# First column half of the embedding product moved into the routing picks of a two-block kernel, and row turns set into the gate product

## The chip, the core and the metric

The kernel runs on one core of a Trainium2 chip. The metric is the time of one execution on the device, in microseconds (us); the median of the timed runs counts. The core has TensorE (PE, matmuls, with its weight loads shown apart as PEld), VectorE (DVE), ScalarE (ACT), GpSimd (POOL) and SyncE (SP). Here SP issues nearly all DMA transfers and GpSimd a few. Every engine works through its own instructions in order and waits on semaphores (`wait_ge(sem, value)`), which other instructions raise (`then_inc`).

## What is computed

Two blocks follow one another on x of 512 rows and 1024 columns in float32. The first mixes rows, sends each row to two of 32 experts and then adds a gated embedding. The change is in the last step, and it borrows room in the routing of the experts:

```python
def first_block(x, p, g_mix, w_in, ..., g_ple, w_pg, w_ple, g_final):
    ...
        x = x + merged @ w_out[i]
        h = rmsnorm(x, g_ffn[i])
        x = x + hier_moe(h, w_grp[i], w_exp[i], w1[i], w3[i], w2[i])
        h = rmsnorm(x, g_ple[i])
        x = x + jax.nn.sigmoid(h @ w_pg[i]) * (p[i] @ w_ple[i])
    return rmsnorm(x, g_final)

def reference(x, p, ...):
    x = first_block(x, p, ...)
    return second_block(x, ...)
```

`p` has 256 columns, so the embedding product `p @ w_ple` is 512 x 256 by 256 x 1024. It depends on nothing that the kernel computes. `hier_moe` takes for each row the best of 4 groups and the two best experts in it.

## The kernel before

**Splits.** Each float32 operand of a matmul is split into a high part, made by ACT as a rounded copy (`w_hi`, `act_hi`, `pT_hi`), and a low part, the rest, made by DVE (`w_lo`, `act_lo`; helper `rest` and `split_lo`). A product then takes three passes: high by high, high by low, low by high. Weights come in chunks of 512 rows by 512 columns through two staging slots (`w_stage`, for one chunk here `pg_stage`) and two pairs of `w_hi`, `w_lo`. So every weight chunk passes SP, ACT and DVE before PE may read it.

**Banks.** `gb` and `mb` are four PSUM banks each. A product tile is 128 rows by 512 columns, one bank.

**The row of events around the change.** (1) The output product `merged @ w_out` (`g_out`, L3400) with the row statistics: ACT sums squares and takes roots (`root`), DVE scales rows (`scale_rows`, L2222 and L2226), PE turns rows with an identity matrix (`turn_rows`, L3425) for the router. (2) The logits (`logits_of`, L3690) and the picks: DVE runs some twenty short operations on 128x128 and smaller tiles (L2596 to L2618), while PE issues 26 identity matmuls that nobody reads (L3702), then sums ranks (L3706, L3711), issues 7 more of them (L3714) and gathers the rows of the first experts (`first_gather`, L3722). (3) The experts in 16 pairs. SP loads six pieces of 2 MB for a pair into a `ring`, and the first two pieces of the second pair ahead of time into `extra`. (4) After the last experts the embedding product: eight tiles (`embedding_tile`, L3923), two column halves of four row tiles, each six matmuls, since 256 rows of weights are two steps of three passes. ACT copies each tile to `ple_tm` (L1640). The four turns of the gained rows (`turn_rows(2, t)`) lie between the tiles; ACT makes `act_hi` (L1646) and DVE `act_lo` (L2213) from each turned row tile. (5) The gate product `h @ w_pg` (`g_pg`, L3400) in two units of 512 columns, each of two chunks of weight rows. The first unit goes chunk by chunk over the four row tiles. The second (`paired_unit`) takes the tiles in the order of `PAIRED = ((0, 0), (1, 0), (0, 1), (1, 1), ...)`, row tile and chunk, so its second chunk is read from the third tile on. ACT makes sigmoids of the tiles (`gate_rows`, L1673); DVE's `embed` and `final_gain` multiply them by the embedding and add to x (L2821, L2823, L2831, a trio for each row tile).

Between `gained_high` and `gate_rows` ACT also makes `w_hi` of `pg_stage` (L1662), four row squares (L1664), a table load with a trial of one element (L1666) and `w_hi` of the second unit's first chunk (L1291). DVE makes the `w_lo` of each of them, and only after the last trio of the first unit that of the second unit's second chunk (L2198).

## Time and profile before

| | |
|---|---|
| median of 3 timed runs | 1666.09 us (1663.88 to 1666.44) |
| profiled execution, span | 1661.6 us |
| PE busy | 1649.0 us, 99% of the span |
| DVE busy | 1042.9 us, 63% |
| ACT busy | 715.6 us, 43% |
| POOL busy | 109.6 us, 7% |
| DMA | 355.65 MB, mean 214 GB/s |

PE is busy nearly all the time, and its granted clock is at full speed in every slice of the span. Busy says only that an instruction runs: the 26 matmuls of L3702 are busy time too. In the timelines below a row gives start and length in us, the engine, the line, the operation, what it writes and reads, and in brackets how long the engine was idle before it and what it had waited for. A matmul of 128x512 is shown with 0.39 us, but its successor starts 0.227 us after it, since they overlap.

### The profile page before, as it was taken

The numbers are of one execution on the slowest core, as the hardware profiler recorded it, in microseconds if no ns is written. First come the engines' busy times: TensorE is split into PE (matmuls) and PEld (weight loads), VectorE is DVE, ScalarE is ACT, GpSimd is POOL, SyncE is SP. The second block draws the span as 40 slices with busy tenths as digits, with TensorE's granted clock in tenths as the row PEclk, the third lists the DMA queues.
The fourth block names the chain that finished last, engine by engine and source line by source line (L and its number), as shares of the span: only waits on it lengthen the run. The fifth ranks groups of instructions, "written<-read, shape, count | busy, mean of one in ns | idle before, by whom it ended". The sixth has DMA issues, their size and how long they took to land.

```text
span 1661.6 us, 25424 instructions
## 1 busy us (share of the span) xinstructions
PE 1649.0 (99%) x10378; PEld 1246.5 (75%) x10378; DVE 1042.9 (63%) x1371; ACT 715.6 (43%) x906; POOL 109.6 (7%) x168
## 2 busy tenths in 40 slices
PE   9999999999999999999999999999999999999998
PEld 7899998864535545453688877788888889889986
DVE  6989777453243334323668746567675577878887
ACT  6576552411101101111456533344642367757775
POOL 4000100000000000000011022210000001000000
PEclk9999999999999999999999999999999999999999
DMA  7232224958999999999441232123353249667864
GB/s 279 66 114 76 102 81 183 400 208 341 427 428 429 429 428 429 427 429 428 185 177 33 100 102 77 51 77 129 114 179 110 92 146 255 158 182 226 202 144 121
DMA packets 92209, 355.65 MB, mean 214 GB/s; under 512 B 7936, under 2 KB 7952, under 8 KB 79824
## 3 DMA queue, kind: packets, MB, share of 16 engines
q1 hardware_dynamic: 79776, 328.04, 50.8%
q0 software_dynamic: 12336, 26.23, 8.0%
q8 instruction: 71, 1.16, 0.3%
q14 instruction: 26, 0.21, 0.0%
HBM read 347.97 MB, written 6.29 MB: 213 GB/s over the span
## 4 chain that ended last, share of the span: by engine, by line
PE 97%; DVE 1%; DMA 1%; ACT 1%; issue 0%; POOL 0%; ACTq 0%; POOLq 0%; DVEq 0%
PE bank L3400 33%; PE bank L3815 13%; PE bank L4267 9%; PE bank L3563 9%; PE bank L3828 7%; PE bank L4242 6%; PE bank L3722 4%; PE bank L3761 4%; PE bank L3998 2%; PE bank L3425 2%; PE bank L3446 1%; DMA stage<-in_w_ff 1%; PE bank L3923 1%; PE bank L4028 1%; PE bank L4051 1%; PE bank L4098 1%
## 5 line engine op out<-in xcount | busy, mean ns | idle before, releaser
L3815 PE MATMUL bank<-ring,xgT 128*64 128x512 f32 x992 | 216.1, 592 | 0.6 <-ACT xgT L1586 0.6
L3400 PE MATMUL bank<-act_hi,w_hi 128*128 128x512 f32 x544 | 215.3, 396 | 0.0
L3400 PE MATMUL bank<-act_hi,w_lo 128*128 128x512 f32 x544 | 212.0, 390 | 0.0
L3400 PE MATMUL bank<-act_lo,w_hi 128*128 128x512 f32 x544 | 211.8, 389 | 0.0
L3815 PEld LDWEIGHTS bank<-ring,xgT 128*64 128x64 f32 x992 | 71.8, 137 | 141.0 <-issue 140.0
L2198 DVE TENSOR_TENSOR w_lo<-w_stage,w_hi 128x2048 fp32r<-128x2048 f32 x51 | 116.9, 2292 | 66.6 <-ACT w_hi L1291 64.9
L1291 ACT ACTIVATE w_hi<-w_stage 128x2048 fp32r<-128x2048 f32 x50 | 96.0, 1921 | 144.8 <-PE bank L3400 133.4
L4267 PE MATMUL bank<-down,part_hi 128*128 128x512 f32 x448 | 138.2, 390 | 0.2 <-issue 0.2
L3400 PEld LDWEIGHTS bank<-act_hi,w_hi 128*128 128x128 f32 x544 | 102.2, 188 | 23.2 <-issue 2.8
L3400 PEld LDWEIGHTS bank<-act_hi,w_lo 128*128 128x128 f32 x544 | 102.1, 188 | 21.7
L1614 ACT ACTIVATE y_hi_sb<-bank,slot_tables 128x512 fp32r<-128x512 f32 x32 | 22.0, 687 | 222.0 <-PE bank L3828 220.7
L3400 PEld LDWEIGHTS bank<-act_lo,w_hi 128*128 128x128 f32 x544 | 102.2, 188 | 20.3
L3828 PE MATMUL bank<-ring,gatedT 128*64 128x512 f32 x512 | 113.4, 595 | 0.9 <-DVE slot_tables L2727 0.9
L2698 DVE TENSOR_TENSOR gated<-gated,bank 128x512 f32<-128x512 f32 x16 | 11.0, 688 | 161.6 <-PE bank L3815 161.6
L4267 PEld LDWEIGHTS bank<-down,part_hi 128*128 128x128 f32 x448 | 83.8, 188 | 18.3 <-issue 1.0
L3828 PEld LDWEIGHTS bank<-ring,gatedT 128*64 128x64 f32 x512 | 35.3, 137 | 70.5 <-issue 66.8
L4267 PE MATMUL bank<-down,part_lo 128*128 128x512 f32 x224 | 87.2, 389 | 0.0
L2673 DVE TENSOR_TENSOR x_tm<-x_tm,bank 128x512 f32<-128x512 f32 x128 | 78.5, 679 | 0.3 <-PE bank L3761 0.3
L2714 DVE SCALAR_TENSOR_TENSOR y_lo_sb<-bank,slot_tables,y_hi_sb 128x512 fp32r<-128x512 f32 x32 | 23.5, 750 | 70.2 <-ACT y_hi_sb L1614 69.9
L4242 PE MATMUL bank<-act_hi,slot_hi 128*128 128x256 f32 x224 | 63.5, 283 | 0.1
L3563 PE MATMUL bank<-row_hi,slot_hi 128*128 128x256 f32 x224 | 63.5, 284 | 0.0
L4242 PE MATMUL bank<-act_lo,slot_hi 128*128 128x256 f32 x224 | 63.4, 283 | 0.0
(587 smaller groups left out, 3778.8 us busy)
## 6 DMA issues: line engine op xcount, KB each, us to landing
ring<-in_w SPq DMA_DIRECT2D x93, 2048.0 KB, 16.3
w_stage<-in_w_in SPq DMA_DIRECT2D x39, 1024.0 KB, 5.0
w_stage<-in_w_ff SPq DMA_DIRECT2D x19, 1024.0 KB, 5.8
b_sum<-in_w_ff POOLq DMA_DIRECT2D x12, 1024.0 KB, 12.0
w_stage<-in_w_out SPq DMA_DIRECT2D x8, 1024.0 KB, 5.0
b_one<-in_w_ff SPq DMA_DIRECT2D x6, 1024.0 KB, 7.5
stage<-in_w_ff SPq DMA_DIRECT2D x5, 1024.0 KB, 6.2
x_tm<-in_x SPq DMA_DIRECT2D x8, 512.0 KB, 9.3
```

The lines of the kernel that those rows point to most:

```text
L1291: act.activation(w_hi[s][:, 0:ktiles, :], w_stage[s][:, 0:ktiles, :], ACT.Copy)\
L2198: dve.tensor_tensor(w_lo[s][:, 0:ktiles, :], w_stage[s][:, 0:ktiles, :], w_hi[s][:, 0:ktiles, :].bitcast(F32), ALU.subtract).then_inc(w_lo ...
L2673: dve.tensor_tensor(xt, xt, bank[:, :], ALU.add).then_inc(moe_added, 1)
L3400: ins = pe.matmul(banks[j][:, :], left, right, start=(kc == 0 and k == 0 and n_pass == 0), stop=(kc == g.chunks - 1 and k == g.ktiles - 1 ...
L3425: return pe.transpose(dst, src, ident[0:rows, 0:rows])
L3563: ins = pe.matmul(bank_of[:, 256 * f:256 * f + 256], left[:, k, cols], right[:, k, :], start=(n in (0, 1, 3) and f == 0 and k == 0 and n_p ...
L3722: return pe.matmul(bank[:, (k % 2) * 2 * P:(k % 2 + 1) * 2 * P], part[:, t, k * P:(k + 1) * P], sel[:, t, :], start=start, stop=(part is x ...
L3761: ins = pe.matmul(bank[:, :], selT[:, t * P:(t + 1) * P], part[:, half], start=(part is y_hi_sb), stop=(part is y_lo_sb))
L3815: ins = pe.matmul(dst[mine, :], xgT[:, 4 * kh + k, slots], up_weights(2 * w + kh, q, k, ahead), start=(kh == 0 and k == 0), stop=(kh == 1 ...
L3828: return pe.matmul(gb[1 + nh][mine, :], gatedT[:, k, mine], ring[4 + k // 2][:, 4 * q + 2 * (k % 2) + nh, :], start=(k == 0), stop=(k == 3 ...
L4242: ins = pe.matmul(bank[:, 256 * f:256 * f + 256], left[:, k, cols], right[:, k, :], start=(n in (0, 1, 3) and f == 0 and k == 0 and n_pass ...
L4267: ins = pe.matmul(part_bank[h][n][j][:, :], left[:, ka, cols], right[:, k, :], start=(part_first[n] and kc == 0 and k == 0 and n_pass == 0 ...
```

## The change

The embedding product of columns 0 to 511 (tiles 0 to 3) is computed during the picks, in the place of the 26 identity matmuls, in banks gb[0], gb[2], gb[3] and mb[0]. For that GpSimd loads `p` and the left half of `w_ple` (512 KB each) once the next to last chunk of the output product is split. ACT makes their high parts between `root(1)` and `row_high(0)`, DVE the low parts before its first row scale and before the logits. ACT copies the four tiles to `early_out`, SP stores them to a buffer in device memory and reads them back into `ple_tm` before the gate product's second unit is loaded. The load of `extra[0]` moves behind these stores on SP, since it now shares its place in SBUF with the early operands. The second half of the embedding product (tiles 4 to 7) stays where all eight were, with only its half of the weights loaded and split again. The turns of row tiles 2 and 3 move into the first chunk of the gate product, before its tiles 1 and 2.

```diff
+    ple_dram = nc.dram_tensor("embedded_half", [NT, P, D // 2], F32).ap()
...
-        ple_stage = at("ple_stage", 29, [P, PD // P, D])
+        HALF = D // 2
+        early_p = at("early_p", 29, [P, PD // P, T])
+        early_p_lo = at("early_p_lo", 29, [P, PD // P, T], F32R)
+        early_ple = at("early_ple", 31, [P, PD // P, HALF])
+        early_ple_lo = at("early_ple_lo", 31, [P, PD // P, HALF], F32R)
+        early_p_hi = at("early_p_hi", 33, [P, PD // P, T], F32R)
+        early_ple_hi = at("early_ple_hi", 35, [P, PD // P, HALF], F32R)
+        early_out = [at(f"early_out{b}", page, [P, 2, HALF]) for b, page in enumerate((19, F + 48))]
+        ple_stage = at("ple_stage", 29, [P, PD // P, HALF])
...
-        ple_hi = at("ple_hi", 37, [P, PD // P, D], F32R)
-        ple_lo = at("ple_lo", 49, [P, PD // P, D], F32R)
+        ple_hi = at("ple_hi", 37, [P, PD // P, HALF], F32R)
+        ple_lo = at("ple_lo", 49, [P, PD // P, HALF], F32R)
...
+        early_bank = (gb[0], gb[2], gb[3], mb[0])
...
+
+        early_stored = (wsp_masked, ln_sd)
+        EARLY_STORED = 1 + 16
+        ple_back, PLE_BACK = lb_sig, 1 + 16
+        early_in, EARLY_IN = params_in, 16 * 9 + 32
...
-            extra_0 = extra[0][:, :, :].rearrange("p k n -> p (k n)")
-            sp.dma_start(extra_0, half_of(0, 1).rearrange("o p q k n -> p (o q k n)")).then_inc(extra_in, 16)
...
+            for b in range(2):
+                sp.wait_ge(out_act, g_ple.tile0 + 4 + 2 * b + 2)
+                sp.dma_start(ple_dram[2 * b:2 * b + 2].rearrange("t p d -> p t d"), early_out[b][:, :, :])\
+                    .then_inc(early_stored[b], 16)
+            sp.wait_ge(ple_tiles, 4)
+            sp.dma_start(extra[0][:, :, :].rearrange("p k n -> p (k n)"),
+                         half_of(0, 1).rearrange("o p q k n -> p (o q k n)")).then_inc(extra_in, 16)
...
             sp.dma_start(pT[:, :, :], A["p"]).then_inc(p_in, 16)
-            sp.dma_start(ple_stage[:, :, :], A["w_ple"][0].rearrange("(k p) n -> p k n", p=P)).then_inc(p_in, 16)
+            sp.dma_start(ple_stage[:, :, :], A["w_ple"][0][:, HALF:D].rearrange("(k p) n -> p k n", p=P))\
+                .then_inc(p_in, 16)
             for m in range(EXTRA, 6):
...
-            sp.wait_ge(p_lo, 3)
+            sp.wait_ge(p_lo, 5)
             load_chunk(g_pg.chunk0, 0, A["w_pg"][0], slice(0, 512), 0)
...
                 .then_inc(w_loaded[1], 16)
+            for b in range(2):
+                sp.wait_ge(early_stored[b], EARLY_STORED)
+            sp.dma_start(ple_tm[:, :, 0:HALF], ple_dram.rearrange("t p d -> p t d")).then_inc(ple_back, 16)
             load_unit(g_pg, 1, A["w_pg"][0], 512)
...
+            pool.wait_ge(w_lo_done, split_count(g_out.chunk1 - 1))
+            pool.dma_start(early_p[:, :, :], A["p"]).then_inc(early_in, 16)
+            pool.dma_start(early_ple[:, :, :], A["w_ple"][0][:, 0:HALF].rearrange("(k p) n -> p k n", p=P))\
+                .then_inc(early_in, 16)
+
             pool.wait_ge(n_sd, rows_count(2, NT - 1))
...
             root(1)
+            act.wait_ge(early_in, EARLY_IN)
+            act.activation(early_p_hi[:, :, :], early_p[:, :, :], ACT.Copy).then_inc(p_hi, 1)
+            act.activation(early_ple_hi[:, :, :], early_ple[:, :, :], ACT.Copy).then_inc(p_hi, 1)
             row_high(0)
...
             row_high(3)
+            for j in range(4):
+                act.wait_ge(ple_tiles, j + 1)
+                act.activation(early_out[j // 2][:, j % 2, :], early_bank[j][:, :], ACT.Copy).then_inc(out_act, 1)
             act.wait_ge(r_shift, 1)
...
                         act.wait_ge(valued, NT if r is None else r * NT + NT)
+                    if first and r is None:
+                        act.wait_ge(early_stored[1], EARLY_STORED)
                     for b in range(2):
...
             split_hi(g_pg.chunk0, 0)
-            for i in range(4):
+            for i in range(4, 7):
                 embedding_out(i)
             gained_high(0)
-            embedding_out(4)
-            gained_high(1)
-            embedding_out(5)
-            embedding_out(6)
-            gained_high(2)
             embedding_out(7)
-            gained_high(3)
+            for t in range(1, NT):
+                gained_high(t)
...
             output_row(1, 4)
+            dve.wait_ge(p_hi, 1)
+            rest(early_p_lo[:, :, :], early_p[:, :, :], early_p_hi[:, :, :]).then_inc(p_lo, 1)
             dve.wait_ge(pe_tiles, (g_out.chunk0 + 2) * 4 + 6)
...
             row_low(2)
+            dve.wait_ge(p_hi, 2)
+            rest(early_ple_lo[:, :, :], early_ple[:, :, :], early_ple_hi[:, :, :]).then_inc(p_lo, 1)
             dve.wait_ge(logits_done, 1)
...
+                if r is None:
+                    dve.wait_ge(early_stored[0], EARLY_STORED)
                 for n in range(2 * NT):
...
-                    dve.wait_ge(p_hi, 3)
+                    dve.wait_ge(p_hi, 5)
                     for b in range(2):
...
                 half = slice(u * 512, (u + 1) * 512)
+                if u == j == 0:
+                    dve.wait_ge(ple_back, PLE_BACK)
                 dve.wait_ge(out_act, g_pg.tile0 + 4 + 4 * u + j + 1)
...
-            for _ in range(26):
-                pe.matmul(gb[0][:, 0:P], ident[:, :], ident[:, :], start=True, stop=True, skip_group_check=True)
+            def embedding(bank, j, left_hi, left_lo, right_hi, right_lo):
+
+                cols = slice(j * P, (j + 1) * P)
+                for k in range(PD // P):
+                    for n, (left, right) in enumerate(((left_hi, right_hi), (left_hi, right_lo), (left_lo, right_hi))):
+                        yield pe.matmul(bank[:, :], left[:, k, cols], right[:, k, :], start=(k == 0 and n == 0),
+                                        stop=(k == PD // P - 1 and n == 2))
+
+            pe.wait_ge(out_dve, g_out.tile1 + 4)
+            pe.wait_ge(p_lo, 2)
+            for j in range(4):
+                for ins in embedding(early_bank[j], j, early_p_hi, early_p_lo, early_ple_hi, early_ple_lo):
+                    pass
+                ins.then_inc(ple_tiles, 1)
             pe.wait_ge(picked, 1)
...
+            pe.wait_ge(out_act, g_ple.tile0 + 4 + 4)
...
-                        pe.wait_ge(p_lo, 2)
+                        pe.wait_ge(p_lo, 4)
...
-                u, j = divmod(i, 4)
-                if u:
-                    pe.wait_ge(out_act, g_ple.tile0 + 4 + j + 1)
-                else:
-                    pe.wait_ge(moe_added, 8 * (PAIRS - 1) + bank_added[j])
-                cols, half = slice(j * P, (j + 1) * P), slice(u * 512, (u + 1) * 512)
-                for k in range(PD // P):
-                    for n, (left, right) in enumerate(((pT_hi, ple_hi), (pT_hi, ple_lo), (pT_lo, ple_hi))):
-                        ins = pe.matmul(gb[j][:, :], left[:, k, cols], right[:, k, half], start=(k == 0 and n == 0),
-                                        stop=(k == PD // P - 1 and n == 2))
-
-                        if i == AHEAD and k == n == 0:
-                            ins.then_inc(ple_tiles, AHEAD)
-                if i >= AHEAD:
+                j = i - 4
+                pe.wait_ge(moe_added, 8 * (PAIRS - 1) + bank_added[j])
+                for n, ins in enumerate(embedding(gb[j], j, pT_hi, pT_lo, ple_hi, ple_lo)):
+
+                    if i == 4 + AHEAD and n == 0:
+                        ins.then_inc(ple_tiles, AHEAD)
+                if i >= 4 + AHEAD:
...
-            pe.wait_ge(p_lo, 3)
-            for i in range(AHEAD):
+            pe.wait_ge(p_lo, 5)
+            for i in range(4, 4 + AHEAD):
...
-                for i in range(AHEAD):
+                for i in range(4, 4 + AHEAD):
...
-            for i in range(AHEAD, 4):
-                embedding_tile(i)
+            embedding_tile(6)
...
-            embedding_tile(4)
+            embedding_tile(7)
...
-            embedding_tile(5)
-            embedding_tile(6)
-            turn_rows(2, 2)
-            embedding_tile(7)
-            turn_rows(2, 3)
...
+                        if j in (1, 2):
+                            turn_rows(2, j + 1)
```

On ACT after the last experts, between the first weight split and the second unit, before:

```order
L1291 ACTIVATE w_hi_88<-w_stage_86 128x2048 [waits pe_tiles,w_loaded0]
L1640 ACTIVATE ple_tm<-bank 128x512 [waits ple_tiles] x4
L1646 ACTIVATE act_hi<-bank 128x4x128 [waits n_tp] x2
L1640 ACTIVATE ple_tm<-bank 128x512 [waits ple_tiles]
L1646 ACTIVATE act_hi<-bank 128x4x128 [waits n_tp] x2
L1640 ACTIVATE ple_tm<-bank 128x512 [waits ple_tiles] x2
L1646 ACTIVATE act_hi<-bank 128x4x128 [waits n_tp] x2
L1640 ACTIVATE ple_tm<-bank 128x512 [waits ple_tiles]
L1646 ACTIVATE act_hi<-bank 128x4x128 [waits n_tp] x2
L1662 ACTIVATE w_hi_89<-pg_stage 128x2048 [waits w_loaded1]
L1664 ACTIVATE sq_tm,ssq<-x_tm 128x1024 x4
L1666 ACT_TABLE_LOAD
```

On ACT at the same place, after:

```order
L1320 ACTIVATE w_hi_88<-w_stage_86 128x2048 [waits pe_tiles,w_loaded0]
L1677 ACTIVATE ple_tm<-bank 128x512 [waits ple_tiles] x3
L1683 ACTIVATE act_hi<-bank 128x4x128 [waits n_tp] x2
L1677 ACTIVATE ple_tm<-bank 128x512 [waits ple_tiles]
L1683 ACTIVATE act_hi<-bank 128x4x128 [waits n_tp] x6
L1695 ACTIVATE w_hi_89<-pg_stage 128x2048 [waits w_loaded1]
L1697 ACTIVATE sq_tm,ssq<-x_tm 128x1024 x4
L1699 ACT_TABLE_LOAD
```

Four copies are gone; the weight split, the squares and the table load still stand behind the last `act_hi`.

On PE at the start of the gate product, behind the last tile of the embedding product, before:

```order
L3425 MATMUL bank<-ident,xn_93 128x128 [waits n_lo,n_xn]
L3425 MATMUL bank<-ident,xn_93 128x128 x3
L3425 MATMUL bank<-ident,xn_93 128x128 [waits n_lo]
L3425 MATMUL bank<-ident,xn_93 128x128 x3
L3400 MATMUL bank<-w_hi_88,act_hi 128x512 [waits out_act,w_lo_done,n_lo]
```

On PE at the same place, behind the last tile of the embedding product, after:

```order
L3747 MATMUL bank<-ple_hi,pT_lo 128x512
L3466 MATMUL bank<-ident,xn_93 128x128 [waits n_xn]
L3466 MATMUL bank<-ident,xn_93 128x128 x7
L3441 MATMUL bank<-w_hi_88,act_hi 128x512 [waits out_act,w_lo_done,n_lo]
L3441 MATMUL bank<-w_lo_90,act_hi 128x512
```

The gate product now follows the turn of row tile 1; in before it followed the turn of row tile 3.

On ACT in the output product's row statistics, before the first high part of a row, after (in before the two early rows are not there):

```order
L1564 ACTIVATE squared_322,row_sums<-x_tm 128x512 [waits out_dve]
L1571 ACTIVATE rstd<-row_sums 128x1 [waits act_own]
L1597 ACTIVATE early_p_hi<-early_p 128x1024 [waits params_in]
L1598 ACTIVATE early_ple_hi<-early_ple 128x1024
L1583 ACTIVATE xn_hi<-xn_92 128x1024 [waits n_xn]
```

A wait for the two early loads (`params_in`) now stands ahead of ACT's later row work.

## Rows read from the trace of the kernel before

**Rows 1.** PE share of the chain that ended last, page part 4, by engine.
```profile
PE 97%; DVE 1%; DMA 1%; ACT 1%; issue 0%; POOL 0%; ACTq 0%; POOLq 0%; DVEq 0%
```

**Rows 2.** the chain in order of time, 809 to 900: start, us, what.
```profile
809.46 2.72 PE bank L3923 x12
...
812.31 2.97 PE bank L3923 x12
...
815.29 0.87 PE bank L3425 x8
...
824.33 38.14 PE bank L3400 x168
```

**Rows 3.** timeline of DVE there: start, length, operation, idle before it, releaser.
```profile
812.61 2.36 DVE L2792 TENSOR_TENSOR xn<-x_tm,gain 128x1024 f32<-128x1024 f32 x2 [0.28 <-DVE x_tm L2673]
...
814.89 2.29 DVE L2198 TENSOR_TENSOR w_lo<-w_stage,w_hi 128x2048 fp32r<-128x2048 f32 x1
...
817.09 1.28 DVE L2213 TENSOR_TENSOR act_lo<-bank,act_hi 128x512 fp32r<-128x512 f32 x2
...
826.90 2.29 DVE L2213 TENSOR_TENSOR w_lo<-pg_stage,w_hi 128x2048 fp32r<-128x2048 f32 x1 [1.00 <-ACT w_hi L1662]
```

**Rows 4.** timeline of ACT there.
```profile
823.98 1.08 ACT L1646 ACTIVATE act_hi<-bank 128x512 fp32r<-128x512 f32 x2
...
824.94 1.93 ACT L1662 ACTIVATE w_hi<-pg_stage 128x2048 fp32r<-128x2048 f32 x1
...
835.32 1.92 ACT L1291 ACTIVATE w_hi<-w_stage 128x2048 fp32r<-128x2048 f32 x1 [2.79 <-PE bank L3400]
```

**Rows 5.** timeline of DVE in the second unit of the gate product.
```profile
837.27 2.29 DVE L2198 TENSOR_TENSOR w_lo<-w_stage,w_hi 128x2048 fp32r<-128x2048 f32 x1 [8.08 <-ACT w_hi L1291]
...
839.48 0.68 DVE L2821 TENSOR_TENSOR ple_tm<-ple_tm,sg_t 128x512 f32<-128x512 f32 x1
...
846.86 0.69 DVE L2821 TENSOR_TENSOR ple_tm<-ple_tm,sg_t 128x512 f32<-128x512 f32 x1 [0.58 <-ACT sg_t L1673]
...
848.93 2.28 DVE L2198 TENSOR_TENSOR w_lo<-w_stage,w_hi 128x2048 fp32r<-128x2048 f32 x1
```

**Rows 6.** timeline of PE there, the third tile's first matmul.
```profile
851.38 0.40 PE L3400 MATMUL bank<-w_hi,act_hi 128*128 128x512 f32 x1
```

**Rows 7.** picks: records of line 3702 (min/median/max ns), timelines of PE, DVE.
```profile
L3702 PE MATMUL bank<-ident x52: 275/275/377, 332.4 to 338.2; 128*128 128x128 f32 x52
...
338.29 0.39 PE L3706 MATMUL bank<-r_any,earlier 128*128 128x128 f32 x2
...
332.50 0.17 DVE L2596 TENSOR_REDUCE r_max<-bank 128x4 f32<-128x16 f32 x1 [1.68 <-PE bank L3690]
...
337.42 0.29 DVE L2610 TENSOR_TENSOR r_any<-r_picks 128x128 f32<-128x128 f32 x1
```

**Rows 8.** timeline of DVE before the row scales.
```profile
319.12 0.16 DVE L2222 RECIPROCAL rstd<-rstd 128x1 f32<-128x1 f32 x1 [4.75 <-PE bank L3400]
```

**Rows 9.** SP at 307; DMA lists of four stretches, us to landing last.
```profile
307.13 1.28 SPq L908 DMA_DIRECT2D ring<-in_w  x3
...
extra<-in_w SPq DMA_DIRECT2D x1, 2048.0 KB, 22.4
...
w_spT<-in_gm_w_sp POOLq DMA_DIRECT2D x1, 512.0 KB, 5.0
...
b_sum<-in_w_ff POOLq DMA_DIRECT2D x1, 1024.0 KB, 12.3
...
q0 software_dynamic: 528, 1.05, 54.7%
q1 hardware_dynamic: 1085, 2.16, 52.6%
```

**Rows 10.** first one-hots on DVE; first use of the extra weights.
```profile
348.04 1.66 DVE L2686 TENSOR_SCALAR place_1h<-iota_place,r_place 128x128 f32<-128x128 f32 x8
...
L3815 PEld LDWEIGHTS bank<-extra,xgT x32: 137/137/137, 375.1 to 381.5; 128*64 128x64 f32 x32
```

## The prediction

> **What bounds the kernel now.** I read four views in this order. The chain of work that ended last says that TensorE (PE) holds 97% of it [rows 1]. So an edit gains only what it takes out of PE's stream, less every new wait of PE. The same chain in order of time, around the first layer's gate product, shows PE's stream there: 48 matmuls of the embedding product in pieces of 12 and 6, four turns of rows of 0.87 us each, then 168 matmuls in 38.14 us, which is 0.227 us a matmul [rows 2]. The timelines of DVE and ACT in that stretch say how early their results are. The timeline of the routing picks and the DMA lists tell whether the moved half finds room there. Times are of the profiled execution (span 1661.6 us). The median of the timed runs, 1666.09, is 4.5 us above it; the gain is taken off that median unchanged.
>
> **What is removed.** 24 matmuls (tiles 0 to 3) leave the stretch from 809.46 to 824.33. At 0.227 us they are 5.44 us of PE's own time, with nothing beside them that hides them: the gross gain.
>
> **What stays late there, first wait.** I replay PE's new row from the pieces of rows 2. Tiles 4 and 5 take 2.72 us from 809.46, the branch costs 0.14 as before, and PE is at 812.31. Tile 6 is half of the 2.97 piece plus its slower start, 1.6 us: 813.9. The turn of row tile 0 needs the first xn; two took 2.36 us from 812.61, so it is there at 813.8: no wait worth counting. Turn 0.87, tile 7 1.4, turn 0.87: PE is free for the gate product at 817.1. But that product needs w_lo of its first weight chunk and act_lo of row tile 0. DVE works without a gap: two xn to 814.97, w_lo from 814.89 for 2.29 us, and the act_lo pair from 817.09 for 1.28, to 818.37 [rows 3]. The change leaves DVE's order alone and all of this waits for nothing that moved. So PE stands from 817.1 to about 818.4, 1.3 us. A product that starts after such a stand is shown in the chain some 0.25 us after its start, so at 818.65 instead of 824.33: 5.7 us earlier. Two turns (0.87 each, and about 0.05 for each slower restart) now lie inside the first chunk: 1.85 us. The second chunk starts 3.85 us earlier.
>
> **Second chunk of weights.** ACT makes w_hi of pg_stage after the last act_hi. In before, the last act_hi pair started at 823.98 and w_hi at 824.94, done at 826.87 [rows 4]; DVE's w_lo took 2.29 more [rows 3]. Now row tile 3 is turned only after the second tile of the gate product, at about 824.85, so its act_hi starts 0.7 later, at 825.55, which is 1.57 us later than before. So w_hi is done at 828.4 and w_lo at 830.75. PE needs it at 835.06 - 3.85 = 831.2. It just fits, by 0.4 us.
>
> **Second wait, the one that decides.** Behind that w_hi on ACT are four squares, a table load and its one-element trial. In before they ended at 835.32 - 2.79 = 832.53, and ACT then waited for PE [rows 4]. They move by the same +1.57, to 834.1. PE has left the slot at 831.2, so the next w_hi starts at 834.1 instead of 835.32: only 1.2 us earlier. DVE's w_lo follows, 837.27 becomes 836.05, the first embed step 839.48 becomes 838.26. DVE then has four trios of 0.7 us operations. A trio takes 2.1 us (846.86 to 848.93). Three lie between 839.48 and 846.86, 7.38 us, so 1.0 us of that was waiting for sigmoids, 0.58 of it in the row; now the sigmoids, released by PE, come early enough. So the last trio starts at 838.26 + 6.35 = 844.6 instead of 846.86 and the w_lo behind it at 846.7 instead of 848.93, done at 849.0 instead of 851.21 [rows 5]. PE reads it in the third tile of the second unit: in before at 851.38, that is 0.17 us after it was ready [rows 6]. Now PE would be there at 847.5 and waits to 849.05: 1.5 us given back. After that ACT and DVE are released by PE's tiles again and I see no third wait. Net gain of this stretch: 3.85 - 1.5 = 2.35 us. Its bounds: 3.85 if the second wait is not there, and 1.35 if that 1.0 us of waiting stays.
>
> **What is put into the picks.** PE filled the picks with 26 identity matmuls, 52 records from 332.4 to 338.2, 6.0 us in all, and the rank sums then started at 338.29. The last pick was done at 337.42 + 0.29 = 337.71 [rows 7]. 24 matmuls of 0.227 are 5.44 us, so PE is free at about 337.95: the rank sums start about 0.2 us earlier, bounded by 0 and 0.5. I take 0.15. DVE's early_ple_lo (two times 0.64 us, as in rows 3) lies in the 1.68 us in which DVE waited for the logits [rows 7]. ACT gets four copies of 0.54 us ahead of its exponentials, in a stretch in which it waits; their reader comes some 5 us later.
>
> **The early loads.** ACT now waits for 1 MB issued by GpSimd, and behind that wait on ACT are all row high parts, behind DVE's early_p_lo all row scales. DVE's scale of the first row began at 319.12 after 4.75 us idle [rows 8]. Before it now stand ACT's copy (1.08) and DVE's remainder (1.28), so the data must land by 316.75. GpSimd issues at about 307.2, with three ring loads of 2 MB issued by SP at 307.13 [rows 9]. Best row: 512 KB from GpSimd with a free queue landed in 5.0 us, so 307.7 + 5.0 + 1.2 for the other half = 313.9, cost 0. Worst row of a shared queue: 1 MB of an adding DMA, 12.3 us, so 320.0, cost 3.2 us. Between them, the window 1371 to 1382 shows both queues at work at once with 54.7% and 52.6% of the engines [rows 9]. At half rate 1 MB takes 4.9 us after 3.8 us of start: 307.7 + 3.8 + 4.9 = 316.4. I take that, cost 0, since the plain loads are nearest to it; but the margin is 0.35 us.
> The Trainium skill (DMA: Bandwidth & Descriptors, "Queues, rings and completion order") says that each DMA engine takes turns between the queue rows that have work, a packet at a time. By it the load gets its half share and the sum stays as it is; were it served behind SP's queue, the sum would be that of the third rival.
>
> **Stores, read back, extra weights.** The stores of 512 KB are issued at about 336 and 338.8; by the 5.0 us of rows 9 they are done by 344, before DVE's one-hots at 348.04 [rows 10], which now wait for the first. The 2 MB of extra[0] move from 308.45 to 338.9, when the queue is empty, and are first used at 375.1 [rows 10]: 36 us for a load that took 22.4 us even behind 6 MB [rows 9]. The ring loads behind them on SP wait for PE anyway. The read back has from about 795 to 838. All cost 0, hidden by these spaces.
>
> **Sum.** -2.35 - 0.15 = -2.5 us: 1666.09 - 2.5 = 1663.6.
>
> **Rivals.** (1) No second wait: if ACT gets through its squares sooner than the records say, or the sigmoids run on, the gain is 3.85 + 0.15 = 4.0: 1662.1. For it speaks that PE's need at 847.5 rests on my replay, against it that only 0.17 us was free in before. (2) The early load lands somewhat late, at 317 to 320: each us past 316.75 goes onto PE's way through the row scales. At 320.0 the sum is 1663.6 + 3.2 = 1666.8. (3) The slower side: SP's queue is served first. extra[0], 2 MB behind 6 MB, landed 22.4 us after 308.45, at 330.85; 1 MB in its place lands 2.4 us earlier, 328.4. PE then stands 11.7 us at the first turn of rows in the output product: 1675.3. It turns slower than before from a landing at 319.3, and by more than 0.2% from 322.6. Against it are the two shares of rows 9. (4) The change does not do what it says: PE's gain is eaten between 851 and the next stage or by DMA, 1666.
>
> **Chances.** Forecast 0.46 (its own range 1662.8 to 1664.8), rival 1 0.28, rival 2 0.13, rival 3 0.05, rival 4 0.08. A measurement here can tell about 0.2%, 3.3 us, from no change. Faster by more: nearly all of rival 1 and the edge of the forecast, 0.29. Slower by more: rival 3 and a little, 0.06. The rest, 0.65, is within. The range reaches from a little under rival 1, 1661.5, to a little over rival 2 at its worst, 1667.2; it leaves out rival 3 and the tails.
>
> **What would show it.** In the profile after: the gate product's first matmul at about -5.7 us against the end of the experts, with PE idle about 1.3 us before it, released by act_lo; a second idle of about 1.5 us, released by w_lo, in the third tile of the second unit; ACT between its last act_hi and its next w_hi without a gap; the rank sums 0.1 to 0.3 us earlier after the logits; early_p_hi starting before 316.8. A start of early_p_hi after 317 and a PE idle before the first row turn would prove rival 2 or 3; a w_lo ready before PE asks for it, rival 1.

## The result and the profile after

| | before | after |
|---|---|---|
| median of the timed runs | 1666.09 us | 1674.17 us (1673.42 to 1675.91) |
| span of the profiled execution | 1661.6 us | 1672.1 us |
| PE's share of the chain | 97% | 91% |

The ratio is 1.0052, with a 95% interval of 1.0041 to 1.0063: the change makes the kernel 8.1 us slower. The two profiled executions stand 10.5 us apart, because the one of before was among its quicker ones: 27 later executions of it took 1664.03 to 1667.33, with a median of 1666.22.

The waits of PE in the profile after (what waits, for what: us in total, times, longest) hold most of the answer in one line:

```profile
PE bank L3466 <- DVE xn L2259: 7.3, 1, 7.3
...
PE bank L3441 <- DVE w_lo L2231: 1.0, 1, 1.0
...
PE bank L3441 <- DVE act_lo L2246: 0.9, 1, 0.9
...
PE bank L3747 <- DVE x_tm L2710: 0.5, 1, 0.5
```

PE stands 7.3 us before the first row turn of the output product. The chain in order of time leads from there back to the early load; it is the piece "DMA early_ple":

```profile
307.90 0.55 POOL early_p L1219
308.45 17.32 DMA early_ple<-in_w_ple
...
325.80 1.06 ACT early_p_hi L1597
...
328.22 1.29 DVE xn L2259
...
329.56 1.97 PE bank L3466 x8
331.52 4.34 PE bank L3441 x12
...
340.90 2.02 PE bank L3731 x64
```

The same place in before, which stands in none of the rows ahead of the prediction (a row of DVE's timeline, then the chain):

```profile
319.32 1.29 DVE L2226 SCALAR_TENSOR_TENSOR xn<-x_tm,rstd,gain 128x1024 f32<-128x1024 f32 x1
```

```profile
321.81 0.87 PE bank L3425 x8
322.68 2.75 PE bank L3400 x12
...
330.46 1.99 PE bank L3690 x64
...
368.59 7.09 PE bank L3828 x32
```

Two things are to be seen. The load landed at 325.8, not at 316.4. And behind the stand PE is slow: eight transposes take 1.97 us in place of 0.87, twelve matmuls 4.34 in place of 2.75. In the timeline the starts of those matmuls lie 0.427 us apart in place of 0.227, and the stretches say why (columns: the window, its length, the busy time of PE, PEld, DVE, ACT and POOL, granted clock, DMA share, GB/s):

```profile
322.00:329.50 7.50, 0.30 (x2) 0.00 (x0) 2.58 (x4) 2.00 (x2) 0.00 (x0) 0.67 0.72 298
329.50:336.00 6.50, 6.44 (x23) 5.46 (x24) 4.64 (x8) 4.00 (x7) 0.00 (x0) 0.59 0.00 0
...
378.60:387.40 8.80, 8.72 (x34) 2.83 (x36) 1.23 (x8) 0.59 (x1) 0.00 (x0) 0.81 0.94 376
```

The granted clock fell to half, 1.2 GHz, while PE stood, and came back at about 335. It fell once more at 378.6, where the first down product of the experts (32 matmuls) took 8.78 us in place of 7.09.

**Where the 10.5 us of the two profiles lie.** Up to 300 us the kernel is 0.5 later by chance, in the first 30 us. From there to the end of the logits (332.45 in before, 342.92 after) it loses 9.99: 7.25 of stand, and 2.7 because the stretch from the first turn to the last logit takes 13.36 in place of 10.64. From the logits to the first gather it gains 0.38. Up to the end of the experts it loses 1.86, of which 1.69 are the second fall of the clock. In the gate stage it gains 2.65. Behind it 1.2 are lost, 0.9 of them behind one load of the second block (13.47 in place of 12.59 us). No line there is touched, but PE's wait behind that load is 1.7 us here and 1.6 to 1.7 in nine of the ten profiles of the experiments below, 0.8 in one of them and 0.9 in the one of before. So whether this is chance or a late effect of the change is open.

The gate stage itself, timeline of PE:

```profile
824.61 0.47 PE L3747 MATMUL bank<-ple_hi,pT_hi 128*128 128x512 f32 x1 [0.50 <-DVE x_tm L2710]
...
830.21 0.50 PE L3441 MATMUL bank<-w_hi,act_hi 128*128 128x512 f32 x1 [0.85 <-DVE act_lo L2246]
...
860.59 0.50 PE L3441 MATMUL bank<-w_hi,act_hi 128*128 128x512 f32 x1 [1.03 <-DVE w_lo L2231]
```

and the chain there:

```profile
830.21 3.06 PE bank L3441 x12
...
860.59 11.18 PE bank L3441 x48
871.77 0.87 PE bank L3466 x8
```

The experts end 11.95 us later than in before. With that taken off, the gate product starts at 818.26 in place of 824.33, the second wait ends at 848.6, and the next row turn of the second unit, 871.77, stands at 859.82 in place of 862.47 (824.33 and 38.14 [rows 2]): 2.65 us earlier.

### The profile page after: what moved, and what is told of

Its sections match the earlier page's. It is cut to its first block, busy times and chain, and to the rows that moved or that the text cites. A ratio compares the mean times of both kernels' runs of the same rounds, so it can differ in the third digit from the quotient of the medians.

```text
span 1672.1 us, 25333 instructions
## 1 busy us (share of the span) xinstructions
PE 1649.2 (99%) x10326; PEld 1243.9 (74%) x10326; DVE 1043.9 (62%) x1373; ACT 717.4 (43%) x908; POOL 112.4 (7%) x170
## 4 chain that ended last, share of the span: by engine, by line
PE 91%; DMA 3%; DVE 3%; ACT 1%; issue 1%; POOL 0%; DVEq 0%; ACTq 0%; POOLq 0%
PE bank L3441 31%; PE bank L3869 13%; PE bank L4310 9%; PE bank L3604 8%; PE bank L3882 6%; PE bank L4285 6%; PE bank L3776 4%; PE bank L3815 3%; PE bank L4041 2%; PE bank L3466 2%; PE bank L3487 1%; DMA ring<-in_w 1%; DMA early_ple<-in_w_ple 1%; DMA stage<-in_w_ff 1%; PE bank L4071 1%
## 5 line engine op out<-in xcount | busy, mean ns | idle before, releaser
L3441 PE MATMUL bank<-w_hi,act_hi 128*128 128x512 f32 x160 | 63.9, 400 | 1.9 <-DVE w_lo L2231 1.0
```

What stands on the lines that cost most here:

```text
L3441: ins = pe.matmul(banks[j][:, :], left, right, start=(kc == 0 and k == 0 and n_pass == 0), stop=(kc == g.chunks - 1 and k == g.ktiles - 1 ...
```

## Why the load was late: three runs on the transfer

My theory after seeing this: each DMA engine takes a packet of GpSimd's queue and a packet of SP's in turn, but the packets are not alike. From 312 to 316 the profile after counts (packets, MB, share of the engines):

```profile
q1 hardware_dynamic: 88, 1.23, 75.0%
q0 software_dynamic: 87, 0.36, 22.7%
```

SP's queue (q1) and GpSimd's (q0) got as many packets, but in the mean 14 KB went in one of SP's and 4 KB in one of GpSimd's. So the early 1 MB ends only about when the 6 MB of the ring do. The rivals: the new steps of ACT and DVE are what delays the turn, GpSimd's queue is slow of itself, or SP's queue goes first.

**Early loads first on SP's queue.**

```diff
-        early_in, EARLY_IN = params_in, 16 * 9 + 32
+        early_in, EARLY_IN = p_in, 32
...
+            sp.dma_start(early_p[:, :, :], A["p"]).then_inc(early_in, 16)
+            sp.dma_start(early_ple[:, :, :], A["w_ple"][0][:, 0:HALF]...).then_inc(early_in, 16)
             for m in range(3, 6):
                 load_half(m, 0)
...
-            pool.dma_start(early_p[:, :, :], A["p"]).then_inc(early_in, 16)
-            pool.dma_start(early_ple[:, :, :], A["w_ple"][0][:, 0:HALF]...).then_inc(early_in, 16)
```

> The changed kernel, with the two early loads (1 MB) issued by SP just ahead of its three ring loads instead of by GpSimd. Theory A (turns by packet: GpSimd's 2 to 4 KB packets alternate with the ring's 16 KB packets, so its 1 MB finishes only with the ring's 6 MB): alone at the head of SP's queue the 1 MB lands by about 312, ACT's early_p_hi starts before 316.8, PE has no idle of over 0.3 us before the first row turn, the clock stays at 1.00 there, and the time is that of before less the 2.65 us seen in the gate stage and 0.35 in the picks: 1663 us (1662 to 1665). Theory B (the wait was not the load but the four new steps on ACT and DVE ahead of the row scales): the stand before the first turn stays above 2 us and the time above 1668.

Measured: 1663.55 us against 1666.22, ratio 0.9984 (0.9975 to 0.9993). The two loads landed 4.5 and 5.5 us after their issue, and PE's waits at 322 and the slow rows are gone:

```profile
early_p<-in_p SPq DMA_DIRECT2D x1, 512.0 KB, 4.5
early_ple<-in_w_ple SPq DMA_DIRECT2D x1, 512.0 KB, 5.5
```

The new steps of ACT and DVE cost nothing when the data are there; theory B falls.

**The ring held back.** GpSimd keeps the loads, SP waits for them:

```diff
             sp.wait_ge(w_lo_done, split_count(g_out.chunk1 - 1))
+            sp.wait_ge(early_in, EARLY_IN)
             for m in range(3, 6):
```

> The changed kernel; GpSimd still issues the early loads, but SP issues its three ring loads only when both have landed. Theory A (turns by packet against the ring): with the ring out of the way GpSimd's 1 MB lands in about 5 to 7 us after 307.9, so by 313 to 315; no stand at the first turn; the ring lands 6 us later than in before, at about 332, still ahead of its first use at 347; time about 1663. Theory C (GpSimd's own queue is slow for these loads): they land at 320 or later even alone, PE stands, time above 1667.

Measured: 1663.38 (ratio 0.9985, 0.9976 to 0.9994). GpSimd's loads took 4.5 and 5.2 us with nothing beside them. Its queue is not slow; theory C falls.

**The ring in small packets.** The bytes and the queues as in the change, but each ring load is two strided halves with runs of 2 KB:

```diff
-                load_half(m, 0)
+                for h, landed in ((0, p_in), (1, ring_in[m])):
+                    sp.dma_start(ring[m][:, :, :].rearrange("p (a h) n -> p h a n", h=2)[:, h, :, :],
+                                 half_of(m, 0)...[:, h, :, :]).then_inc(landed, 16)
...
+            pe.wait_ge(p_in, 48)
             experts_pe(None)
```

> The changed kernel; GpSimd issues the early loads beside the ring loads as there, but the three ring loads are cut into packets of 2 KB instead of 16 KB (each as two strided halves), with the same bytes. Theory A (turns by packet): GpSimd's share is now half or more, its 1 MB lands at about 313 to 315, and the stand goes: about 1663, up to 1665 if the ring itself is slower. Theory D (SP's queue goes first, or GpSimd's load starts only as SP's ends, whatever the packets): landing stays at about 325, PE stands 7 us, time 1673 to 1676.

Measured: 1664.10 (ratio 0.9990, 0.9981 to 0.9999). The loads, issued beside the same 6 MB, took 5.5 and 7.8 us in place of 11.5 and 17.3:

```profile
early_p<-in_p POOLq DMA_DIRECT2D x1, 512.0 KB, 5.5
early_ple<-in_w_ple POOLq DMA_DIRECT2D x1, 512.0 KB, 7.8
```

ACT began early_p_hi at 316.62, 0.36 us after it was free: just in time. Where both queues have work, the turns are seen, from 314 to 315 us (packets, MB, share):

```profile
q0 software_dynamic: 55, 0.21, 67.2%
q1 hardware_dynamic: 58, 0.12, 34.4%
```

A packet of GpSimd's with 4 KB now stands against one of 2 KB. Two things changed beside the size: the ring is six transfers of 1 MB in place of three of 2 MB, and SP takes 11.15 us to issue them in place of 1.28. But SP's queue did not run dry. At that pace SP had issued two of the six, 2 MB, by 312, and the queue had moved 0.57 MB from 308 on. So the size of the other queue's packets is what set the share, and theory D falls. The turns are not one for one at all times, though: over 312 to 316 SP's queue got 394 packets and GpSimd's 197, which is 0.78 and 0.69 MB. The ratio of the packet sizes gives the direction, not the exact share.

**The readers moved instead of the load.** The late load stays; ACT makes both early high parts after `routed_out(2)`, DVE both remainders just before its wait for the logits:

```diff
             root(1)
-            act.wait_ge(early_in, EARLY_IN)
-            act.activation(early_p_hi...), act.activation(early_ple_hi...)
             row_high(0)
...
             routed_out(2)
+            act.wait_ge(early_in, EARLY_IN)
+            act.activation(early_p_hi...), act.activation(early_ple_hi...)
```

> The changed kernel with GpSimd's late loads as they are, but with the readers moved: ACT makes both early high parts after the turned rows of tile 2 (instead of ahead of row_high(0)), DVE both early remainders just ahead of its wait for the logits. Theory K (the cost was the place of the wait in the in-order queues, not the late landing): the load still lands at about 325.5, PE has no stand at the first turn and full clock, two DVE remainders (2.5 us) fill the 1.7 us of waiting and delay the picks by 0.8 to 1.5: 1664 to 1665.5. Theory L (a landing at 325.5 is too late in any place): above 1668.

Measured: 1663.22 against 1666.10 (ratio 0.9985, 0.9976 to 0.9994), so theory K holds. ACT starts the high part at 329.94 with no wait; PE waits 0.47 us for the last remainder:

```profile
329.94 1.08 ACT L1604 ACTIVATE early_p_hi<-early_p 128x1024 fp32r<-128x1024 f32 x1
...
334.12 0.47 PE L3747 MATMUL bank<-early_ple_hi,early_p_hi 128*128 128x512 f32 x1 [0.47 <-DVE early_ple_lo L2246]
```

A transfer that lands 9 us late does no harm if nothing else queues behind the wait for it.

## What the stand cost beside its length: the clock

**58 identity matmuls ahead of the first turn**, in the changed kernel:

```diff
+            def filled_turn():
+                for _ in range(58):
+                    pe.matmul(mb[3][:, 0:P], ident[:, :], ident[:, :], start=True, stop=True, ...)
+                turn_rows(1, 0)
+
-            paired_unit(g_out, 1, {7: lambda: turn_rows(1, 0)})
+            paired_unit(g_out, 1, {7: filled_turn})
```

> The changed kernel, with 58 identity matmuls of 128x128 that nobody reads put on PE ahead of the first row turn, to fill the stand with work (6.7 us at 0.115 each, in place of 7.25 us of idle). Theory E (the stand also costs by the clock: after it the granted clock is 0.5 to 0.63 and a matmul takes 0.427 us in place of 0.227): the clock stays at 1.00, the tail of the output product runs at 0.227, and 2 to 2.5 us come back; with the second dip at 378 gone as well 1.7 more, so 1670 to 1672. Theory F (the slow stretch comes from the transfers or from the start after any wait): nothing comes back, 1674.

Measured: 1676.76 (ratio 1.0064, 1.0050 to 1.0078). I had taken half the length of one: in float32 each shows as two records, and the 58 took 12.95 us, 5.2 more than the stand asked for. The clock stayed at 1.00, and from the first turn to the last logit it took 10.67 us. So 5.2 us went in and 2.7 came back; the run was too coarse to be more than a sign for theory E.

**31 of them**, the same edit with `range(31)`:

> The changed kernel with 31 identity matmuls ahead of the first row turn. The 58 of the run before took 12.95 us, 0.223 each, more than the stand; 31 are 6.9 us against the stand of 7.25. Theory E (an idle PE loses its clock, and the slow rows after it are part of the price): the first turn starts where it does in the changed kernel, the clock stays at 1.00 to the logits, the stretch from the first turn to the end of the logits takes 10.7 us in place of 13.36, and the time is 1674.2 less 2.7: 1671.5 (1670.5 to 1672.5). Theory F (filling gives nothing): 1674.

Measured: 1669.73 against 1666.10 (ratio 1.0022, 1.0013 to 1.0031), 4.4 us less than the changed kernel and below the range that was expected. PE now works to within 0.34 us of the turn:

```profile
321.83 7.08 PE L3725 MATMUL bank<-ident 128*128 128x128 f32 x62
...
329.00:340.00 11.00, 10.75 (x172) 9.59 (x172) 10.85 (x14) 8.99 (x17) 0.00 (x0) 1.00 0.50 191
```

The turn starts nearly where it does in the changed kernel (329.25 and 329.56; the load landed 0.3 us earlier). From the turn to the last logit it took 10.95 us in place of 13.36. So hardly anything is won but the clock, 2.4 us, 2.7 up to the logits with the earlier start. The rest of the 4.4 is about as much as the second fall of the clock costs, which this profile doesn't have. But the profile with 58 has it, so it doesn't follow from the stand, and the rest stays unexplained by these two runs.

**Four identity matmuls ahead of the first down product**, in a version with the early loads on SP and the squares early (below):

```diff
                     if first:
+                        if r is None:
+                            for _ in range(4):
+                                pe.matmul(gb[2][:, 0:P], ident[:, :], ident[:, :], ...)
                         pe.wait_ge(valued, 1 if r is None else r * NT + 1)
```

> The version with the early loads first on SP and the squares early (1661.72), with four identity matmuls of 0.22 us ahead of PE's wait for slot_tables (0.88 us of idle) before the first down product. In four of the ten profiles so far the granted clock falls right behind that idle time (32 matmuls in 8.7 to 8.8 us in place of 7.09), in six it does not. Theory M (that small stand after 16 narrow matmuls sets it off): with it filled the product takes 7.09 to 7.2 in the profile, more executions have a granted clock of 1.00, and the median falls by up to 1.5, to 1660.3 to 1661.2. Theory N (it comes from elsewhere, the transfers or chance): the median stays at 1661.7.

Measured: 1661.62 against 1665.53 (ratio 0.9976, 0.9966 to 0.9985), on another chip than the eight experiments before it in time. The product took 7.09 us:

```profile
367.20 1.06 PE L3900 MATMUL bank<-ident 128*128 128x128 f32 x8
368.25 7.09 PE L3884 MATMUL bank<-ring,gatedT 128*64 128x512 f32 x32
```

None of ten executions had a clock as low as 0.998, against two of eight without the edit; but of the executions of before beside them only two of 20 had it, where it had been eleven of 27 and eight of 30 earlier. The median did not move (1661.62 and 1661.72), and set against before the gain is no larger (3.9 and 4.4 us). This is inconclusive: theory M is neither shown nor refuted.

## The gate stage: the turns and the second wait

**Turns 2 and 3 back ahead of the gate product**, with the early loads on SP:

```diff
-            turn_rows(2, 1)
+            for t in range(1, NT):
+                turn_rows(2, t)
...
-                        if j in (1, 2):
-                            turn_rows(2, j + 1)
```

> As the version with the early loads first on SP (1663.55), but the turns of row tiles 2 and 3 stand ahead of the gate product again. Replay: DVE gives xn of row tile 3 some 4.7 us after w_lo starts, so the gate product starts about 1.4 us earlier than in before instead of 6, and with w_hi of the second weight chunk made earlier there is no second wait. Theory G (the turns' new place is worth the idle time before the product, minus the second wait): 0.9 to 1.3 us slower than that version, 1664.6. Theory H (DVE's and ACT's chain behind the product sets the end of the first unit either way): no difference, 1663.5.

Measured: 1667.11 (ratio 1.0005, 0.9996 to 1.0014), 3.6 us slower than with the turns inside, not 1.1. PE waits 2.31 and 0.80 us for xn, the second wait is gone as the replay said, but behind the waits PE is slow again, at a clock of 0.57 from 820 to 828:

```profile
820.04 1.53 PE L3464 MATMUL bank<-ident,xn 128*128 128x128 f32 x8 [2.31 <-DVE xn L2829]
822.37 1.97 PE L3464 MATMUL bank<-ident,xn 128*128 128x128 f32 x8 [0.80 <-DVE xn L2829]
...
820.00:828.00 8.00, 7.17 (x27) 5.97 (x28) 6.09 (x8) 5.42 (x8) 0.00 (x0) 0.57 0.27 104
```

By the granted clock of whole executions the fall seems not to come in each of them: it was 0.996 in five of eleven (1667.1 to 1668.7 us) and 0.998 or 0.999 in five (1664.7 to 1667.4).

**The same with the two waits filled**, nine and three identity matmuls:

```diff
+            pe.wait_ge(out_act, g_ple.tile0 + 4 + 5)
             for t in range(1, NT):
+                for _ in range((0, 0, 9, 3)[t]):
+                    pe.matmul(gb[0][:, 0:P], ident[:, :], ident[:, :], ...)
                 turn_rows(2, t)
```

The added wait keeps these matmuls out of gb[0] until ACT has read it.

> The version with the turns back ahead of the gate product (1667.11), with nine identity matmuls in PE's 2.31 us wait ahead of the turn of row tile 2 and three in the 0.80 us ahead of row tile 3. Theory O (that version was 3.6 us slower rather than the 1.1 expected, because the wait also took the clock: 1.0 in place of 0.227 grows to 0.427 for some ten matmuls and the turns take 1.5 to 2.0): no dip at 820 to 828, and 2 to 2.7 us come back: 1664.4 to 1665.2. Theory P (the loss is all waiting): 1667.

Measured: 1664.31 against 1665.53 (ratio 0.9994, 0.9985 to 1.0003), on the same chip as the run with the four identity matmuls. That is 2.8 us back (2.2 when each is set against the executions of before beside it), as theory O has it, and 0.8 (1.5) above the version with the turns inside:

```profile
818.22 2.17 PE L3997 MATMUL bank<-ident 128*128 128x128 f32 x18
820.69 1.09 PE L3464 MATMUL bank<-ident,xn 128*128 128x128 f32 x8 [0.30 <-DVE xn L2829]
```

So the new place of the turns is worth about 1 us of waiting, as the replay says, and 2 to 3 us of clock, which it did not know of.

**Squares early**, with the early loads on SP:

```diff
-            for t in range(1, NT):
-                gained_high(t)
+            gained_high(1)
+            for t in range(3):
+                x_square(t)
+            gained_high(2)
+            x_square(3)
+            act.activation(table_col[:, :], one_col[:, :], ACT.Sigmoid)
+            gained_high(3)
...
-            for t in range(NT):
-                act.activation(sq_tm[:, t, :], x[:, t, :], ACT.Square, ...)
-            act.activation(table_col[:, :], one_col[:, :], ACT.Sigmoid)
```

> As the version with the early loads first on SP (1663.55), but ACT makes three of its row squares before act_hi of row tile 2 and the fourth with the table load before act_hi of row tile 3, in its idle time there (3.65 and 2.53 us), instead of all behind w_hi of pg_stage. Theory I (the second wait, 1.05 us of PE released by w_lo, comes from ACT being late with the next w_hi through the squares): the wait falls to 0 to 0.3 and the time to 1662.6. Theory J (the wait comes from DVE's trios, which follow the sigmoids at PE's pace): w_lo is ready no earlier, the wait stays at 1 us, 1663.5.

Measured: 1661.72 against 1666.10, ratio 0.9975 (0.9964 to 0.9985). The second wait is gone from PE's list. ACT is free before PE leaves the slot and DVE waits for sigmoids again (the row of w_hi in ACT's timeline, then DVE's):

```profile
832.92 1.92 ACT L1318 ACTIVATE w_hi<-w_stage 128x2048 fp32r<-128x2048 f32 x1 [3.09 <-PE bank L3443]
```

```profile
844.47 0.69 DVE L2864 TENSOR_TENSOR ple_tm<-ple_tm,sg_t 128x512 f32<-128x512 f32 x1 [0.55 <-ACT sg_t L1708]
...
846.53 2.29 DVE L2233 TENSOR_TENSOR w_lo<-w_stage,w_hi 128x2048 fp32r<-128x2048 f32 x1
```

Theory I holds for the wait: it was ACT's squares and table load. The median fell by 1.8 us (1.7 against the executions of before), where the wait was 1.05 and 1662.6 was expected; the rest is not accounted for. This version and the one with four identity matmuls more beat both kernels, with about 4 us less than before.

## Why the prediction was wrong

**The early loads, wrong: the step that failed.** It reads "At half rate 1 MB takes 4.9 us after 3.8 us of start: ... 316.4. I take that, cost 0". The load landed at 325.8, 9.4 us later, and PE stood 7.25 us where cost 0 was forecast. The half rate was read from the shares of one window of before, 54.7% and 52.6% of the engines from 1371 to 1382 [rows 9], as if both queues had worked side by side all that time. They had not. From 1373 to 1377 GpSimd's queue moved nearly alone, and from 1379 to 1382 only SP's (packets, MB, share; the times of packets overlap, so a share can pass 100%):

```profile
q0 software_dynamic: 394, 0.80, 109.6%
...
q1 hardware_dynamic: 3, 0.01, 0.5%
```

```profile
q1 hardware_dynamic: 597, 1.19, 104.8%
```

Only from 1371 to 1373 did both move much, 109 and 115 packets of 2 KB. So the window showed neither half a rate nor packets of unlike size. In the changed kernel GpSimd's packets were of 4 KB and SP's of 14 KB in the mean, and equal turns gave GpSimd's queue 22.7% of the engines. That the engines take turns a packet at a time is what the Trainium skill says (DMA: Bandwidth & Descriptors, "Queues, rings and completion order"), and the counts of 88 and 87 packets agree. I drew the wrong conclusion from it: a half share of turns is no half share of bytes.

The third rival came near in time (1675.3) with the wrong reason, by luck. SP's queue was not served first: GpSimd's load landed 2.6 us before the 328.4 of that rival, while the ring's packets still ran until near 328. Its 11.7 us of standing were in truth 7.25 us of standing and 2.7 us of slow clock. I had given it 0.05.

**The deadline, some 1.3 us too strict.** I charged each us past 316.75. The load came 9.05 past it and PE stood 7.25, 1.8 less. In before xn of row tile 0 was there at 320.61 (319.32 and 1.29), and PE turned it only some 1.1 us later; that slack I had left out. The copy and the remainder took 2.2 us together, not 2.36, since they overlap. The last 0.5 is the profile's shift from the first 30 us.

**The price of a stand, wrong by its clock.** Nowhere did I charge more than the length of a wait. The stand cost 2.7 us more, because PE worked at half the clock behind it, until about 335.

**The gate stage, right in mechanism and nearly in size.** First wait: said 1.3 us, released by act_lo; measured 0.85 there and 0.50 at the third tile, released by x_tm, which I had kept at 0.14. Product earlier by 5.7: measured 6.07, since act_lo was there 0.17 us sooner than in my replay and the product began 0.06 us behind it, where I had put 0.25. Second wait in the third tile of the second unit, released by w_lo: said 1.5, measured 1.03, since w_lo was done at 848.6 (said 849.0). Net 2.35 said, 2.65 measured. ACT ran from act_hi of row tile 3 through w_hi, the squares and the table load to the next w_hi without a gap, as said. The first rival, no second wait, was wrong for this change, and became true with the squares early.

**The picks, right in sign.** Said 0.15 us earlier, with a bound of 0.5; measured 0.38.

**Stores, read back, extra weights, right.** Nothing waits for the stores or the read back. The moved load of `extra[0]` shows no wait either; of the loads of the ring, 0.17 us more of waiting came at the end of the experts.

**The sum without the failed step.** With the load in time, 1663.55, 1663.38 and 1664.10 were measured where 1663.6 was forecast for the change. The stand and the slow clock behind it are 9.99 us in the profiles, of the 10.6 us between 1663.6 and 1674.17.

## What to carry to other kernels

Where a small load on one queue must come in time beside large ones on another, reckon its share by bytes per packet, not by queues: put it at the head of the same queue, hold the large loads back, or let its reader stand where nothing else queues behind it. Price a wait of PE by its length and by what the next matmuls cost at half the clock; a wait that can't be taken away is cheaper filled with matmuls nobody reads, if they are no longer than it. And when an edit frees PE, look for the next engine that works without a gap: moving its work into its own idle time was worth 1.7 us here, beside the 2.7 us of the rest.

## What the runs showed of the hardware that I had not expected

- Two queues at once had equal packet counts (88 and 87 in 4 us), but 1.23 and 0.36 MB. With the larger packets cut from 16 KB to 2 KB, the same 512 KB loads took 5.5 and 7.8 us in place of 11.5 and 17.3. The packets of the first, 4 KB, against 2 KB of the other then came one for one in some microseconds (55 and 58), but one to two over 4 us (197 and 394).
- The clock fell to half in a wait of 7.25 us (behind it a matmul of 512 columns came every 0.427 us in place of 0.227) and also around two of 2.31 and 0.80 us, close together, and cost 2.7 and 2.2 to 2.8 us. Behind single waits of 0.85 to 1.66 us in the gate stage no profile shows it fall. Behind the 0.88 us before the first down product, which follows 16 narrow matmuls, it fell in four of ten profiles (before, after and the first eight experiments), for 1.6 to 1.7 us; in the profile of before it did not. That the same program falls or not from one execution to the next fits the Trainium skill (TensorE: Matmul & The Clock Gate, "Part 1: The HAM clock gate"), which has the gate follow how busy PE has been lately, and differ between runs of one kernel; no run here shows what decides it in a single execution.
- A float32 identity matmul of 128x128 costs 0.22 to 0.23 us, two records of 0.11.
